# Five raw weight buffers in place of three, with a DMA scratch of 1 KB in place of 16 KB

## The chip, the cores and the metric

The kernel runs on one Trainium2 chip, as one program on 8 cores that don't talk to each other. A core has TensorE (matmul), VectorE, ScalarE, GpSimd and SyncE (here a queue that issues DMAs; SP in the profile), SBUF as working memory, PSUM for matmul results, and 16 DMA engines that bring data from HBM. The metric is device time in microseconds (us) of the slowest core, beginning to end of one launch.

## The reference

One trunk layer of a streaming encoder over 512 tokens of width 2048, in fp32:

```
h = RMSNorm(x)
q_a, k_a, v_a, q_b, k_b, v_b = split(h @ w_in)
o_a = sliding-window attention with sinks and rotary (16 heads, 4 key heads)
o_b = stick-breaking attention (16 heads, strictly causal)
x += (sigmoid(gate_a) * (o_a @ w_branch_a) + sigmoid(gate_b) * (o_b @ w_branch_b)) @ w_out
x += CrossAttention(RMSNorm(x), RMSNorm(mem)) @ w_xo        (4 heads, 256 memory tokens)
x += (silu(f @ w_g) * (f @ w_u)) @ w_down,  f = RMSNorm(x)
return RMSNorm(x)
```

All weights are read once. The gates come from h as well (`h @ w_gate + b_gate`).

## The kernel before

**Tiling.** Each core computes 64 of the 512 tokens and reads the whole weight set, since every token needs all of it; keys and values of the second mixer it computes for all 512. The weights are laid out as 248 units of 1 MB, 128 partitions by 2048 fp32 words, in the order in which TensorE uses them (`STREAM`): first eight "v" and eight "k" units (heavy: many matmuls each) between 52 light units of `kv_a`, `q_a`, `q_b` and `gate` (units 0 to 67, called the first part), then `branch_a`, `branch_b` with the memory units `mem` behind some of them, `out`, `x_q`, `x_out`, eleven rounds of four `ffn_gate` and four `ffn_up` units, and `down`.

**A unit's way.** SP loads the unit into a raw buffer (L442 to L456). ScalarE copies it, rounded to fp32r, into a slot `w_hi` (L576). VectorE subtracts that from the raw one and writes the rest to `w_lo` (L827). TensorE multiplies with both parts, which keeps fp32 accuracy. The raw buffer is free again when the subtraction is done (`lo_done`), the `w_hi` and `w_lo` slot when TensorE is done with the unit (`unit_done`). There are three slots of `w_hi` and `w_lo`, four after the first part.

**Raw buffers.** `RAW_SLOTS` buffers rotate from the start. Two more (`late_raw`), which lie over h of the first part's end, join at unit 74, and two more at units 119 and 120 of the stream (`RAW_LATE`). Each new one waits for the matmuls that last read the memory under it: unit 67 for the first pair, the end of `x_q` and of memory unit 7 for the second. So there are 3, then 5, then 7 buffers. The loads of x (four blocks, `x_in`, ahead of v units 0 to 3) and of the memory tokens (two blocks, `mem_in`, ahead of units 77 and 80) go through the same buffers (`ARRIVALS`). At each arrival the plan takes the buffer whose last content came longest ago, and SP waits for that content's last reader: `lo_done` for a unit, h's low part and the squares for a block of x, the low part and GpSimd's squares for a block of memory. SP issues in the order of the stream, so a wait holds back everything behind it; after unit 10 it also waits for the rotary angles and loads two masks, and after unit 76 it loads the core's own x.

**Order on the engines.** ScalarE and VectorE run through `ARRIVALS` in the same order. Between units they run stages (norms, attention heads, turns of the results), each put by hand some turns behind the matmuls that it needs (`STAGES`, `RUN_BEFORE`). GpSimd sums the squares of x, adds gate biases, and squares and adds up the two memory blocks (`mem_part`, L507 to L515) after the first part; VectorE makes the memory's low part in loops of eight instructions (L1063).

Of the kernel before, what the change touches and what calls it, by code (L numbers as in the profile page):

```python
# [19 lines left out]
CORES = 8  # L20
# [132 lines left out]

RAW_SLOTS = 3
RAW_LATE = [(FIRST_LATE + 6, H_FREE), (FIRST_LATE + 6, H_FREE)]
RAW_LATE += [(TURN["mem", 7] + 8, end_of("x_q", 0)), (TURN["mem", 7] + 9, TURN["mem", 7])]
RAW_SLOT, RAW_BEFORE, RAW_USE = [], [], []
last_in = [-1] * RAW_SLOTS  # L160
used, in_parts = ([0] * (RAW_SLOTS + len(RAW_LATE)) for _ in range(2))
for n, arrival in enumerate(ARRIVALS):
# [73 lines left out]
def build(nc, w, xT, xOwn, memT, params, rope_const, pos, sb_bias, swa_bias, out):  # L236
# [3 lines left out]
    with ctx:  # L240
        def sb(name, shape, dt=F32, stack=ctx):
            return stack.enter_context(nc.sbuf_tensor(name, shape, dt))

        def sem(name):
            return ctx.enter_context(nc.semaphore(name))
# [58 lines left out]

        raw = [sb(f"raw{n}", [P, UK * BW]) for n in range(RAW_SLOTS)] + late_raw
        w_hi = [sb(f"w_hi{n}", [P, UK * BW], F32R) for n in range(SLOTS)] + late_hi
# [35 lines left out]

        raw_in = [sem(f"raw_in{n}") for n in range(RAW_SLOTS + len(RAW_LATE))]
        part_in = [[sem(f"part_in{n}_{b}") for b in range(NB)] for n in range(len(IN_PARTS))]
# [72 lines left out]
        def _(sp_):  # L417
            sp_.dma_start(pos_t[:, 0:P].bitcast(I32), pos).then_inc(pos_in, 16)
            for n, (kind, i) in enumerate(ARRIVALS):
                before = RAW_BEFORE[n]  # L420
                if before is not None:
# [8 lines left out]
                    else:  # L430
                        sp_.wait_ge(lo_done, at_ + 1)
                elif RAW_SLOT[n] >= RAW_SLOTS:

                    sp_.wait_ge(unit_done, RAW_LATE[RAW_SLOT[n] - RAW_SLOTS][1] + 1)
                dst = raw[RAW_SLOT[n]]
# [997 lines left out]
```

## Time and profile before

| | us |
|---|---|
| median of 3 runs | 934.68 |
| lowest run | 934.01 |
| profiled execution, span of the slowest core (core 6) | 933.4 |
| spans of the eight cores | 924.2 to 933.4 |
| TensorE matmul busy | 780.0 (84%) |
| VectorE busy | 698.6 (75%) |
| ScalarE busy | 592.2 (63%) |
| GpSimd busy | 91.9 (10%) |
| HBM read | 267.32 MB, 287 GB/s over the span |

The profiled execution has no other time than its span; the timed runs' lowest and median lie 0.6 and 1.3 us over it. Busy shares are means over stages with different limits, so the stages have to be read apart. Even cores span 930.5 to 933.4 us, odd ones 924.2 to 928.8.

### The profile page before, as it was taken

The numbers are of one execution on the slowest core, as the hardware profiler recorded it, in microseconds if no ns is written. First come the engines' busy times: TensorE is split into PE (matmuls) and PEld (weight loads), VectorE is DVE, ScalarE is ACT, GpSimd is POOL, SyncE is SP. The second block draws the span as 40 slices with busy tenths as digits, with TensorE's granted clock in tenths as the row PEclk, the third lists the DMA queues.
The fourth block names the chain that finished last, engine by engine and source line by source line (L and its number), as shares of the span: only waits on it lengthen the run. The fifth ranks groups of instructions, "written<-read, shape, count | busy, mean of one in ns | idle before, by whom it ended". The sixth has DMA issues, their size and how long they took to land.

```text
span 933.4 us, 8893 instructions; the slowest of 8 cores (924.2 to 933.4 us)
## 1 busy us (share of the span) xinstructions
PE 780.0 (84%) x3422; PEld 615.1 (66%) x3422; DVE 698.6 (75%) x511; ACT 592.2 (63%) x503; POOL 91.9 (10%) x87
## 2 busy tenths in 40 slices
PE   5999998999999985598997898777777777777766
PEld 4777887878888864486785676566565555555544
DVE  3577668677776777987873788877778777778877
ACT  4756564556555678366764587677677667665664
POOL 3340002000000005301120500000000000000000
PEclk9999999999999998799997889999999999899998
DMA  7667885757777778599998689999999999999994
GB/s 189 227 222 280 265 275 205 253 221 234 256 258 244 251 233 304 208 323 330 341 341 303 226 268 334 341 351 325 342 344 345 322 343 343 338 331 341 344 323 180
DMA packets 41514, 268.43 MB, mean 288 GB/s; under 512 B 4864, under 2 KB 5632, under 8 KB 9984
## 3 DMA queue, kind: packets, MB, share of 16 engines
q1 hardware_dynamic: 41184, 267.80, 84.7%
q8 instruction: 27, 0.44, 0.2%
q14 instruction: 15, 0.12, 0.0%
q10 hardware_dynamic: 288, 0.06, 0.0%
HBM read 267.32 MB, written 0.52 MB: 287 GB/s over the span
## 4 chain that ended last, share of the span: by engine, by line
DMA 30%; PE 28%; DVE 18%; ACT 13%; issue 8%; POOL 1%; SPq 1%; ACTq 0%; DVEq 0%; POOLq 0%
DMA raw<-w_stream 17%; DMA late_raw<-w_stream 12%; DVE w_lo L827 10%; ACT w_hi L576 9%; PE light_ps L1207 6%; PE light_ps L1208 5%; PE heavy_ps L1136 3%; PE heavy_ps L1138 3%; PE heavy_ps L1137 3%; DVE late_lo L827 2%; DVE mem_both L1063 2%; PE heavy_ps L1119 1%; DMA raw<-x_t 1%; PE heavy_ps L1121 1%; PE heavy_ps L1120 1%
## 5 line engine op out<-in xcount | busy, mean ns | idle before, releaser
L827 DVE TENSOR_TENSOR w_lo<-raw,w_hi 128x2048 fp32r<-128x2048 f32 (+1 forms) x143 | 312.5, 2194 | 131.2 <-ACT w_hi L576 130.9
L576 ACT ACTIVATE w_hi<-raw 128x2048 fp32r<-128x2048 f32 (+1 forms) x143 | 256.1, 1803 | 142.0 <-PE light_ps L1208 75.0
L827 DVE TENSOR_TENSOR w_lo<-late_raw,w_hi 128x2048 fp32r<-128x2048 f32 (+1 forms) x78 | 157.8, 2045 | 36.6 <-ACT w_hi L576 36.6
L1207 PE MATMUL light_ps<-w_hi,act 128*128 128x512 f32 x312 | 134.3, 431 | 51.9 <-DVE w_lo L827 49.7
L576 ACT ACTIVATE w_hi<-late_raw 128x2048 fp32r<-128x2048 f32 (+1 forms) x78 | 133.1, 1712 | 40.0 <-DMA late_raw<-w_stream 37.0
L1208 PE MATMUL light_ps<-w_lo,act 128*128 128x512 f32 x312 | 128.1, 410 | 0.0
L1207 PEld LDWEIGHTS light_ps<-w_hi,act 128*128 128x128 f32 x312 | 61.6, 197 | 79.5 <-DVE w_lo L827 65.2
L1207 PE MATMUL light_ps<-w_hi,h 128*128 128x512 f32 x192 | 76.1, 396 | 2.6 <-DVE w_lo L827 2.6
L1207 PE MATMUL light_ps<-w_hi,hidden 128*128 128x512 f32 x132 | 57.7, 437 | 23.5 <-DVE w_lo L827 23.4
L1208 PE MATMUL light_ps<-w_lo,h 128*128 128x512 f32 x192 | 75.0, 390 | 0.0
L1208 PEld LDWEIGHTS light_ps<-w_lo,act 128*128 128x128 f32 x312 | 61.9, 198 | 11.6
L1226 PEld LDWEIGHTS after_ps<-both,y 128*128 128x128 f32 x440 | 61.1, 204 | 12.6 <-issue 8.0
L1226 PE MATMUL after_ps<-both,y 128*128 128x64 f32 x440 | 59.1, 281 | 6.7 <-ACT y L576 6.5
L1119 PE MATMUL heavy_ps<-w_hi,h 128*128 128x512 f32 x128 | 51.6, 403 | 15.1 <-DVE w_lo L827 14.4
L561 POOL TENSOR_TENSOR t<-x,par 128x256 f32<-128x256 f32 x12 | 13.9, 1160 | 510.2 <-DVE x L827 481.3
L827 DVE TENSOR_TENSOR late_lo<-late_raw,late_hi 128x2048 fp32r<-128x2048 f32 x25 | 57.6, 2303 | 8.4 <-ACT late_hi L576 8.4
L1136 PE MATMUL heavy_ps<-h,w_hi 128*128 128x512 f32 x128 | 54.7, 428 | 1.9 <-DVE v L858 1.9
L1208 PE MATMUL light_ps<-w_lo,hidden 128*128 128x512 f32 x132 | 55.1, 417 | 0.0
L576 ACT ACTIVATE late_hi<-late_raw 128x2048 fp32r<-128x2048 f32 x25 | 47.8, 1912 | 11.1 <-DMA late_raw<-w_stream 10.4
L1207 PEld LDWEIGHTS light_ps<-w_hi,hidden 128*128 128x128 f32 x132 | 26.9, 204 | 37.8 <-DVE w_lo L827 32.4
L827 DVE TENSOR_TENSOR late_lo<-raw,late_hi 128x2048 fp32r<-128x2048 f32 (+1 forms) x23 | 46.0, 2010 | 6.8 <-ACT late_hi L576 6.7
L1138 PE MATMUL heavy_ps<-h,w_lo 128*128 128x512 f32 x128 | 50.8, 397 | 0.0
(229 smaller groups left out, 1305.6 us busy)
## 6 DMA issues: line engine op xcount, KB each, us to landing
raw<-w_stream SPq DMA_DIRECT2D x150, 1024.0 KB, 8.1
late_raw<-w_stream SPq DMA_DIRECT2D x91, 1024.0 KB, 16.3
raw<-w_stream SPq DMA_DIRECT2D x16, 256.0 KB, 8.2
raw<-x_t SPq DMA_DIRECT2D x3, 1024.0 KB, 6.1
late_raw<-w_stream SPq DMA_DIRECT2D x12, 256.0 KB, 16.3
raw<-mem_t SPq DMA_DIRECT2D x2, 1024.0 KB, 11.0
raw<-x_t SPq DMA_DIRECT2D x4, 256.0 KB, 8.2
x<-x_own SPq DMA_DIRECT2D x1, 512.0 KB, 15.6
```

Of the source, the lines that this page charges most:

```text
L561: nc.gpsimd.tensor_tensor(t[:, tiles_, :], x[:, tiles_, :], over_tokens(gain + NB * n, NB), ALU.mult).then_inc(gained, 1)
L576: return nc.scalar.activation(dst, src, ACT.Copy, **kw)
L827: return nc.vector.tensor_tensor(dst, a, b, op)
L1063: nc.vector.scalar_tensor_tensor(mem_both[:, 1, m, :], src[:, NM * k:NM * (k + 1)], par[:, G_MEM + m:G_MEM + m + 1], f(mem_both[:, 0, m, : ...
L1119: mm(dst, at_h, hi, start=k == 0, stop=False)
L1120: mm(dst, at_h, lo, start=False, stop=False)
L1136: mm(dst, hi, h_high(k), start=k == 0, stop=False)
L1137: mm(dst, hi, h_low(k), start=False, stop=False)
L1138: last = mm(dst, lo, h_high(k), start=False, stop=k == KT - 1)
L1207: mm(dst, tokens, hi, start=k == 0, stop=False)
L1208: last = mm(dst, tokens, lo, start=False, stop=k == end)
L1226: last = mm(dst[:, T * b:T * (b + 1)], y[i % 2][:, P * b:P * (b + 1)], both[:], start=True, stop=True)
```

## The change

The number of raw buffers that rotate from the start goes from three to five, so there are 5, then 7, then 9. Each takes 8 KB of each partition. The program is built with a dynamic DMA scratch of 1 KB a partition in place of the default 16 KB, which gives the room. The plan (`RAW_SLOT`, `RAW_BEFORE`) is worked out anew by the same rule, so a load waits for a release two arrivals earlier in the rotation; the late buffers still join at units 74, 75, 119 and 120. No instruction of ScalarE, VectorE, GpSimd or TensorE is added, removed or moved.

```diff
-RAW_SLOTS = 3
+RAW_SLOTS = 5
...
-    nc = bacc.Bacc("TRN2", target_bir_lowering=False, num_devices=CORES)
+    nc = bacc.Bacc("TRN2", target_bir_lowering=False, num_devices=CORES, dynamic_dma_scratch_size=1024)
```

## Rows read from the trace of the kernel before

**Rows 1.** Windows of core 6: length, each engine's busy us, PEclk, DMA share, GB/s.
```profile
0.00:70.00 70.00, 55.62 (x234) 44.66 (x234) 40.51 (x51) 38.97 (x42) 27.86 (x23) 1.00 0.67 213
70.00:338.00 268.00, 260.18 (x1214) 211.16 (x1213) 194.77 (x149) 158.30 (x145) 10.04 (x9) 0.99 0.72 248
338.00:400.00 62.00, 39.32 (x179) 31.68 (x180) 53.48 (x47) 40.32 (x48) 20.04 (x11) 0.81 0.78 255
400.00:490.00 90.00, 85.22 (x399) 70.77 (x398) 71.34 (x49) 62.21 (x47) 15.39 (x20) 0.98 0.99 335
490.00:545.00 55.00, 42.81 (x173) 32.97 (x173) 31.96 (x30) 31.40 (x38) 15.39 (x20) 0.78 0.73 251
545.00:905.00 360.00, 279.62 (x1161) 210.83 (x1160) 285.08 (x160) 246.35 (x166) 1.47 (x2) 0.95 1.00 339
```

**Rows 2.** Waits of SP's queue: us in total, times, longest us.
```profile
SPq L456 <- DVE w_lo L827: 622.9, 189, 10.3
```

**Rows 3.** Chain of waits after 545 us: start, us, what.
```profile
601.76 1.92 ACT w_hi L576
...
800.40 1.92 ACT w_hi L576
```

**Rows 4.** The page: DMA queues, and DMA issues with median us to landing.
```profile
q1 hardware_dynamic: 41184, 267.80, 84.7%
...
raw<-x_t SPq DMA_DIRECT2D x3, 1024.0 KB, 6.1
```

**Rows 5.** Timeline of SP's queue, 541 to 545: start, us, line, what.
```profile
541.50 0.33 SPq L456 DMA_DIRECT2D late_raw<-w_stream  x1
```

**Rows 6.** Timeline of SP's queue, 17 to 33 us.
```profile
17.91 0.33 SPq L449 DMA_DIRECT2D raw<-x_t  x1
```

**Rows 7.** Instruction groups of TensorE, core 6, 20 to 60: busy, mean ns, idle before.
```profile
L1119 PE MATMUL heavy_ps<-w_hi,h 128*128 128x512 f32 x41 | 16.3, 397 | 3.5 <-DVE w_lo L827 3.5
```

**Rows 8.** Timeline of VectorE, core 6, 320 to 329 (units 67, 68).
```profile
320.64 2.29 DVE L827 TENSOR_TENSOR w_lo<-raw,w_hi 128x2048 fp32r<-128x2048 f32 x1 [1.41 <-ACT w_hi L576]
...
326.08 2.29 DVE L827 TENSOR_TENSOR w_lo<-raw,w_hi 128x2048 fp32r<-128x2048 f32 x1 [2.43 <-ACT w_hi L576]
```

**Rows 9.** Timeline of VectorE, core 3 (units 67 and 75).
```profile
315.92 2.29 DVE L827 TENSOR_TENSOR w_lo<-raw,w_hi 128x2048 fp32r<-128x2048 f32 x1 [1.34 <-ACT w_hi L576]
...
353.82 5.56 DVE L827 TENSOR_TENSOR late_lo<-late_raw,late_hi 128x2048 fp32r<-128x2048 f32 x1 [1.02 <-ACT late_hi L576]
```

**Rows 10.** Timeline of SP's queue, core 6, 338 to 392.
```profile
338.06 0.33 SPq L456 DMA_DIRECT2D raw<-w_stream  x1
...
380.64 3.06 SPq L456 DMA_DIRECT2D raw<-w_stream  x2
```

**Rows 11.** Timeline of GpSimd, core 6: first memory block's multiply.
```profile
360.96 3.60 POOL L507 TENSOR_TENSOR kv_x<-raw 128x2048 f32<-128x2048 f32 x1 [13.45 <-DMA raw<-mem_t]
```

**Rows 12.** Timeline of VectorE, core 6, 351 to 391.
```profile
352.20 2.29 DVE L827 TENSOR_TENSOR w_lo<-raw,w_hi 128x2048 fp32r<-128x2048 f32 x1 [5.38 <-ACT w_hi L576]
...
363.34 3.37 DVE L827 TENSOR_TENSOR w_lo<-raw,w_hi 128x2048 fp32r<-128x2048 f32 x1 [1.52 <-ACT w_hi L576]
366.63 13.98 DVE L1063 SCALAR_TENSOR_TENSOR mem_both<-raw,par,mem_both 128x256 fp32r<-128x256 f32 x8
...
388.00 3.24 DVE L1063 SCALAR_TENSOR_TENSOR mem_both<-raw,par,mem_both 128x256 fp32r<-128x256 f32 x8
```

**Rows 13.** Timeline of TensorE, core 6, 415 to 426.
```profile
424.77 0.79 PE L1207 MATMUL light_ps<-w_hi,act 128*128 128x512 f32 x1 [3.41 <-DVE w_lo L827]
```

**Rows 14.** Timeline of TensorE, core 3, the same unit.
```profile
417.89 0.50 PE L1207 MATMUL light_ps<-w_hi,act 128*128 128x512 f32 x1 [1.13 <-DVE w_lo L827]
```

**Rows 15.** Timeline of ScalarE, core 6, before the scores of the cross-attention.
```profile
488.53 1.92 ACT L576 ACTIVATE w_hi<-late_raw 128x2048 fp32r<-128x2048 f32 x1 [1.60 <-DMA late_raw<-w_stream]
```

**Rows 16.** Spans of two cores and their mean granted clock.
```profile
core 5: 928.8 us, clock 0.959
core 6: 933.4 us, clock 0.947
```

## The prediction, made before the changed kernel was timed

> **What bounds the kernel now.** I read the windows by stage first [rows 1]. The reader is to see that the limit changes along the way. From 70 to 338 us TensorE is busy 260.2 of 268 us while the DMA engines are busy 0.72 of the time: the matmuls set the pace and loads wait for buffers. From 338 to 400 TensorE falls to 39.3 of 62 us and VectorE is busy 53.5: VectorE sets the pace. From 400 to 490 both TensorE (85.2 of 90) and DMA (0.99) are full. From 490 to 545, cross-attention and the two norms, nothing is full and DMA drops to 0.73. From 545 to 905 DMA is at 1.00 and 339 GB/s, while VectorE, the next engine, has 285.1 of 360 us: loads set the pace.
>
> The queue's own waits come next [rows 2]: SP stood 622.9 us, 189 times, for a subtraction w_lo. A buffer is free when its unit's low part is made, so in most of the run the number of raw buffers is what holds SP back. Where loads set the pace this costs nothing; it costs where the stream stood still shortly before it became the limit.
>
> Last, the chain of waits in that long stretch [rows 3]. Two of its ScalarE copies, the same one of the round of eight units (four gate, four up) and eight rounds apart, start at 601.76 and 800.40: 198.64 us for 64 units, 3.10 us a unit. 1.05 MB at 339 GB/s [rows 1] gives the same.
>
> **The change, part by part.** The scratch: 267.80 MB go through one hardware queue, SP's [rows 4], and the source has no DMA issued by GpSimd. I cost the smaller scratch at nothing; a loss is not excluded, but nothing in the trace would carry it. No instruction, byte or order of work is added or removed: 2 of the buffers are new, so each load of the stream may be issued when the buffer two releases earlier falls free. Four places follow.
>
> *Refill before the long stretch: 6.2 us.* The last time that the load queue runs dry is at 541.50, when the subtraction of unit 120 frees a buffer and SP issues unit 127's load, seven units on [rows 5]. With nine buffers in rotation there the same release issues unit 129, two units further. From there DMA is at 1.00 to 905 [rows 1], so the end comes two transfers earlier: 2 x 3.10 = 6.2 us. It needs the consumers to be able to take the larger backlog; VectorE's 285.1 of 360 us leaves them a fifth. Bounds: 0, if the consumers can't catch up, and 6.2. SP's wait for the end of memory unit 7, ahead of unit 120's load, now also stands in front of the loads of units 121 and 122, which have free buffers; both follow at once, and ScalarE comes to them only after unit 120, whose low part is done at 541.50 [rows 5], so I cost it at nothing; without that cover it would be the transfers themselves, 6.2 us.
>
> *Start: 3.5 us on the slowest cores.* The second block of x is issued at 17.91 [rows 6], only when the first has been squared, since all three buffers are taken. With five, it and unit 2 go out right behind the first three transfers. TensorE's stops between 20 and 60 us, all ended by a subtraction whose data came late, sum to 3.5 us [rows 7]. They should go, and the stretch behind them is TensorE's, so the shift lasts. Core 3, whose loads came sooner, ends unit 67's subtraction 4.7 us before core 6 (315.92 against 320.64) [rows 8, 9]. Bounds 0 and 4.7; I take the row's 3.5. SP's wait for the rotary angles after unit 10 is reached earlier and hides behind five buffers full of units 6 to 10: nothing.
>
> *Memory block, 338 to 400: 2.5 us.* Unit 73's load is issued at 338.06, when unit 70 is done [rows 10]. With five buffers it waits for unit 68, done at 326.08 + 2.29 = 328.4 [rows 8]. At 6.1 us for a lone load [rows 4] and 3.10 for each behind it, units 73 to 76, the half-size own x and the first memory block land by 328.4 + 6.1 + 3 x 3.10 + 1.55 + 3.10 = 348.5. GpSimd's squares of it, which now start at 360.96 on its landing [rows 11], start there. While GpSimd runs, VectorE stands: the same loop of eight takes 13.98 us beside it and 3.24 without, a w_lo 3.37 instead of 2.29 [rows 12]. Started at 348.5, the first multiply, 3.60 us [rows 11], falls into the 5.38 us that VectorE idles before 352.20, where now it covers only the 1.52 us idle before 363.34 [rows 12]: 3.60 - 1.52 = 2.1 us, and a little for the adds behind. I take 2.5. Bounds: a loss of 3.3, if it holds one more subtraction as on core 3 (5.56 for 2.29) [rows 9], and a gain of 10.7 (13.98 - 3.24), if all of it is out of the loop's way. The value lies near the low bound because most of the adds, and the second block, still meet busy VectorE. The Trainium skill (SBUF — State Buffer, "Who interferes with whom") has a VectorE instruction with two SBUF inputs and a GpSimd one that reads SBUF exclude each other for a whole instruction. The trace agrees (13.98 against 3.24), and by that rule only GpSimd time that falls into VectorE's idle time is saved, up to 3.6 us; by the row of the free loop alone it would be 10.7.
>
> *400 to 490: 3.5 us on core 6, 1 on the faster ones.* SP issues unit 80's load only at 380.64, when the memory loop has freed a buffer [rows 10]; with two more buffers units 80 and 81 are in by then. TensorE's stop of 3.41 us before 424.77 is 1.13 on core 3, whose loads were ahead: 2.3 us [rows 13, 14]. A ScalarE wait of 1.60 us for a load, in front of the copy that the scores need [rows 15], goes too. 2.3 + 1.6 = 3.9; I take 3.5, bounds 0 and 5.0 (both waits whole).
>
> **The sum.** Core 6: 6.2 + 3.5 + 2.5 + 3.5 = 15.7, from its span 933.4 to 917.7 [rows 16]. Core 5 at 928.8, taken to be like core 3 without the stops at the start, gets 6.2 + 2.5 + 1 = 9.7: 919.1. The slowest core decides: 918 in span. The median 934.68 stands 1.3 over the profiled span; with that, **919 us**, 1.7% faster.
>
> **Rivals.** *More of the memory block is freed (24%).* If GpSimd is through with the first block before VectorE's loop begins, the loop costs nearer 3.24 than 13.98. For it: of GpSimd's 20.0 us in this stretch [rows 1] the first block's half, begun at 348.5, would end near 358.5, ahead of the loop's 366.63 [rows 12]. Against it: the second block isn't issued before unit 74's subtraction and may meet the loop in the first one's place. Price 8 in place of 2.5: 913 (908 to 916).
>
> *The refill alone (13%).* The gains before 490 are lost again, as the chain of attention heads, not loads, ends the waits at 338 to 360 (VectorE's 5.38 us idle is ended by ScalarE [rows 12]). 934.7 - 6.2 = 928.5 (923 to 931).
>
> *Bandwidth, nothing gained (5%).* DMA reads at 339 GB/s in the long stretch whatever waits in the queue; if transfers in flight at once slow one another and the partner core, deeper queues bring nothing, and the scratch neither: 934 (931 to 936). Against it: DMA shares of 0.67 to 0.78 before 400 and 0.73 before 545 [rows 1]. The Trainium skill (DMA: Bandwidth & Descriptors, "Where 436 GB/s comes from") says that loads from HBM end at about 358 GB/s a core. The 339 GB/s of the long stretch lie near it; 213 to 255 before 400 do not, so there the rule leaves room.
>
> *Slower (6%).* GpSimd's squares move into the subtractions of units 73 to 76, which lie on the chain through ScalarE, VectorE and TensorE, and each is held as on core 3, 5.56 for 2.29 us: 4 x 3.27 = 13.1, while the memory loop still meets the second block. It decides when the first block lands after about 352, when VectorE's idle time is over. 934.7 + 13.1 - 6.2 - 3.5 = 938 (936 to 953).
>
> **Numbers.** 52% for the forecast (916 to 923). Its median is 919; 910 to 929 leaves out about 4% below and 15% above. A measurement of this kernel can tell about 2% from no change: under 916.0 lie the first rival and 2% of the forecast, 0.26; over 953.4 lies 0.02; 0.72 between.
>
> **What would show it.** Right: no TensorE stop by w_lo between 20 and 60 us; the second x block issued before 12 us; GpSimd's first memory multiply before 352; the release that now issues unit 127 issues unit 129; DMA at 1.00 from about 530 to 890; still 3.10 us a unit. Wrong: w_lo over 4 us at 345 to 360; a dry queue after 545; a unit costing over 3.15 us in the long stretch; the end set by an odd core with none of the earlier gains.

## The result and the profile after

The changed kernel takes 920.6 us (median of 4 runs, 920.05 to 922.53). The ratio to the kernel before is 0.9852, 95% interval [0.9822, 0.9881]: 1.5% faster. 919 was forecast. The ratio leaves out executions in which one die was held back at a lower clock. In two later series the same kernel came to 0.9893 [0.9795, 0.9991] and 0.9868 [0.9853, 0.9883]. A ratio is always to the kernel before in the same series.

The profiled execution's slowest core spans 920.7 us, against 933.4 before. The cores of the changed kernel:

```profile
core 5: 920.7 us, clock 0.952
core 6: 914.2 us, clock 0.952
```

The slowest core is now core 5, not core 6 [rows 16]. In the four timed runs it is core 5, 1, 7 and 5. The windows of core 6, with the columns of [rows 1]:

```profile
0.00:70.00 70.00, 58.33 (x250) 47.32 (x250) 48.35 (x55) 42.24 (x47) 31.20 (x23) 1.00 0.86 262
338.00:400.00 62.00, 43.11 (x212) 35.43 (x211) 56.39 (x49) 43.86 (x50) 24.34 (x11) 0.86 0.82 267
400.00:490.00 90.00, 84.03 (x390) 68.08 (x389) 69.96 (x49) 59.41 (x49) 15.37 (x20) 0.98 1.00 339
490.00:545.00 55.00, 46.68 (x217) 37.60 (x216) 39.20 (x29) 37.56 (x38) 15.51 (x20) 0.91 0.90 296
545.00:905.00 360.00, 280.34 (x1147) 210.89 (x1146) 287.46 (x175) 247.63 (x177) 2.32 (x3) 0.94 0.98 332
```

Read the DMA share, the second last column: 0.67 has become 0.86 at the start and 0.73 has become 0.90 in the stretch ahead of the long one. Those are the places where the load queue used to stand still. The 400 to 490 row was full before and is full now.

To see where the time came from, the span is cut at six events that every core has, each read from the timelines and counted from the core's own first instruction: the end of unit 67's subtraction, the first matmul of memory unit 0, the first matmul of the cross-attention's scores, the end of unit 120's subtraction, the landing of unit 190, and the last instruction. The table gives what each stretch became shorter by, in us (a minus means longer).

| stretch | core 6: forecast, measured | core 5: forecast, measured | mean of 8 cores |
|---|---|---|---|
| start to unit 67 (the start) | 3.5, 3.8 | 0, 0.1 | 1.8 |
| to memory unit 0 (memory block) | 2.5, 3.8 | 2.5, 2.4 | 3.0 |
| to the scores (400 to 490) | 3.5, 4.6 | 1, 1.7 | 2.9 |
| to unit 120 | 0, 2.7 | 0, -2.1 | -0.5 |
| to unit 190's landing (refill) | 6.2, 7.9 | 6.2, 6.0 | 6.5 |
| to the end | 0, -3.6 | 0, 0.0 | -1.6 |
| sum | 15.7, 19.2 | 9.7, 8.1 | 12.1 |

**The refill.** SP's queue on core 6 around the release that issued unit 127 before, then the subtraction that gives it, unit 120's:

```profile
518.51 8.48 SPq L456 DMA_DIRECT2D late_raw<-w_stream  x2
```
```profile
524.35 2.29 DVE L827 TENSOR_TENSOR w_lo<-late_raw,w_hi 128x2048 fp32r<-128x2048 f32 x1 [1.38 <-ACT w_hi L576]
```

The subtraction ends at 526.64. SP's row joins two issues: unit 128's at 518.51, and one that ends at 526.99, so that it began at 526.67, when unit 120 was done. This second one is unit 129's. The same release issued unit 127 before [rows 5]: two units further, as forecast.

**The start.** The second block of x is issued at 8.77 us instead of 17.91 [rows 6], and of TensorE's 3.5 us of stops between 20 and 60 us [rows 7] 0.5 are left:

```profile
8.77 0.67 SPq L449 DMA_DIRECT2D raw<-x_t  x1
```
```profile
L1119 PE MATMUL heavy_ps<-w_hi,h 128*128 128x512 f32 x46 | 18.0, 392 | 0.5 <-DVE w_lo L827 0.5
```

**The memory block.** GpSimd and VectorE of core 6; L507 and L510 are GpSimd's squares and adds of a block, L1063 is VectorE's loop of eight:

```profile
346.37 3.60 POOL L507 TENSOR_TENSOR kv_x<-raw 128x2048 f32<-128x2048 f32 x1 [2.67 <-DMA raw<-mem_t]
350.05 10.31 POOL L510 TENSOR_TENSOR kv_x<-kv_x 128x1024 f32<-128x1024 f32 x3
362.15 4.27 POOL L507 TENSOR_TENSOR kv_x<-late_raw 128x2048 f32<-128x2048 f32 x1 [1.33 <-DMA late_raw<-mem_t]
366.50 4.68 POOL L510 TENSOR_TENSOR kv_x<-kv_x 128x1024 f32<-128x1024 f32 x3
```
```profile
348.40 3.72 DVE L827 TENSOR_TENSOR w_lo<-raw,w_hi 128x2048 fp32r<-128x2048 f32 x1 [5.38 <-ACT w_hi L576]
352.86 3.63 DVE L827 TENSOR_TENSOR w_lo<-late_raw,w_hi 128x2048 fp32r<-128x2048 f32 x1
356.41 3.35 DVE L827 TENSOR_TENSOR late_lo<-late_raw,late_hi 128x2048 fp32r<-128x2048 f32 x1
362.88 10.63 DVE L1063 SCALAR_TENSOR_TENSOR mem_both<-raw,par,mem_both 128x256 fp32r<-128x256 f32 x8
380.38 3.25 DVE L1063 SCALAR_TENSOR_TENSOR mem_both<-late_raw,par,mem_both 128x256 fp32r<-128x256 f32 x8
```

The first multiply starts at 346.37 instead of 360.96 [rows 11], 2.0 us of it while VectorE is idle. The adds behind it then meet the subtractions of units 73 to 75: 3.72, 3.63 and 3.35 us in place of 2.29, and the adds take GpSimd 10.31 us there. The loop takes 10.63 us instead of 13.98 [rows 12], and what it meets now is the second block, from 362.15 on. Beside the loop GpSimd loses nothing: its adds take 4.68 us there, and 4.66 is the least in any profile here. So the collision moved and shrank a little; it did not go.

**400 to 490.** TensorE's stop of 3.41 us [rows 13] is the 1.13 that core 3 had [rows 14], and ScalarE's 1.60 us wait for a load ahead of the scores [rows 15] is gone:

```profile
414.88 0.50 PE L1207 MATMUL light_ps<-w_hi,act 128*128 128x512 f32 x1 [1.13 <-DVE w_lo L827]
```
```profile
476.23 1.92 ACT L576 ACTIVATE w_hi<-raw 128x2048 fp32r<-128x2048 f32 x1 [0.18 <-PE heavy_ps L1154]
```

### The profile page after: what moved, and what is told of

Its sections match the earlier page's. It is cut to its first block, busy times and chain, and to the rows that moved or that the text cites. A ratio compares the mean times of both kernels' runs of the same rounds, so it can differ in the third digit from the quotient of the medians.

```text
span 920.7 us, 8893 instructions; the slowest of 8 cores (911.8 to 920.7 us)
## 1 busy us (share of the span) xinstructions
PE 776.5 (84%) x3422; PEld 611.5 (66%) x3422; DVE 699.3 (76%) x511; ACT 589.8 (64%) x503; POOL 100.4 (11%) x87
## 4 chain that ended last, share of the span: by engine, by line
PE 40%; DMA 28%; DVE 17%; ACT 9%; issue 4%; SPq 2%; POOL 0%; ACTq 0%; DVEq 0%; POOLq 0%
DMA raw<-w_stream 19%; DVE w_lo L827 10%; DMA late_raw<-w_stream 9%; PE light_ps L1207 7%; PE light_ps L1208 6%; ACT w_hi L576 5%; PE heavy_ps L1136 3%; DVE late_lo L827 3%; PE heavy_ps L1119 3%; PE heavy_ps L1138 3%; PE heavy_ps L1137 3%; PE heavy_ps L1121 3%; PE heavy_ps L1120 3%; PE heavy_ps L1152 2%; PE heavy_ps L1154 2%
## 5 line engine op out<-in xcount | busy, mean ns | idle before, releaser
L827 DVE TENSOR_TENSOR w_lo<-raw,w_hi 128x2048 fp32r<-128x2048 f32 (+1 forms) x162 | 348.7, 2164 | 124.8 <-ACT w_hi L576 124.5
L576 ACT ACTIVATE w_hi<-raw 128x2048 fp32r<-128x2048 f32 (+1 forms) x162 | 286.2, 1783 | 129.4 <-PE light_ps L1208 84.2
L1207 PE MATMUL light_ps<-w_hi,act 128*128 128x512 f32 x312 | 132.7, 425 | 46.9 <-DVE w_lo L827 44.8
L827 DVE TENSOR_TENSOR w_lo<-late_raw,w_hi 128x2048 fp32r<-128x2048 f32 (+1 forms) x59 | 122.8, 2094 | 34.4 <-ACT w_hi L576 34.2
L576 ACT ACTIVATE w_hi<-late_raw 128x2048 fp32r<-128x2048 f32 (+1 forms) x59 | 101.9, 1736 | 33.4 <-DMA late_raw<-w_stream 28.3
L827 DVE TENSOR_TENSOR late_lo<-raw,late_hi 128x2048 fp32r<-128x2048 f32 (+1 forms) x30 | 62.0, 2074 | 7.3 <-ACT late_hi L576 7.2
L1119 PE MATMUL heavy_ps<-w_hi,h 128*128 128x512 f32 x128 | 51.7, 404 | 11.6 <-DVE w_lo L827 10.9
L576 ACT ACTIVATE late_hi<-raw 128x2048 fp32r<-128x2048 f32 (+1 forms) x30 | 52.2, 1742 | 9.6 <-DMA raw<-w_stream 9.4
L1121 PE MATMUL heavy_ps<-w_hi,h 128*128 128x512 f32 x128 | 50.9, 397 | 0.0
L1120 PE MATMUL heavy_ps<-w_lo,h 128*128 128x512 f32 x128 | 50.8, 397 | 0.0
## 6 DMA issues: line engine op xcount, KB each, us to landing
late_raw<-w_stream SPq DMA_DIRECT2D x8, 256.0 KB, 15.7
```

The lines of the kernel that those rows point to most:

```text
L576: return nc.scalar.activation(dst, src, ACT.Copy, **kw)
L827: return nc.vector.tensor_tensor(dst, a, b, op)
L1119: mm(dst, at_h, hi, start=k == 0, stop=False)
L1120: mm(dst, at_h, lo, start=False, stop=False)
L1121: last = mm(dst, at_l, hi, start=False, stop=k == KT - 1)
L1207: mm(dst, tokens, hi, start=k == 0, stop=False)
```

## Experiments

The stretches of every profile, mean over the eight cores, in us. Read down a column: a kernel that undoes one part of the change loses that part's stretch and keeps the others. The first two rows are one series, runs 1 to 4 the next, then runs 5 to 8, runs 9 to 11, and run 12; the kernel before was timed in each, but only the first has its profile. The same kernel's stretches differ between series by up to 4.5 us (unit 120 to 190 of the changed kernel: 196.9, 201.4, 198.9), so a stretch is compared within its series where it can be.

| kernel | start | to mem 0 | to scores | to 120 | to 190 | to end | sum |
|---|---|---|---|---|---|---|---|
| before | 320.5 | 75.9 | 96.3 | 42.8 | 203.4 | 189.7 | 928.6 |
| changed, first series | 318.7 | 72.9 | 93.4 | 43.3 | 196.9 | 191.3 | 916.5 |
| scratch alone | 322.5 | 76.0 | 96.1 | 42.7 | 203.7 | 190.9 | 931.9 |
| refill alone | 321.8 | 76.3 | 96.7 | 43.1 | 197.6 | 191.3 | 926.8 |
| no refill | 318.9 | 72.7 | 93.8 | 43.3 | 206.5 | 192.3 | 927.5 |
| late start | 322.3 | 72.6 | 93.4 | 43.1 | 197.6 | 191.3 | 920.3 |
| changed, second series | 318.9 | 73.0 | 94.5 | 43.0 | 201.4 | 191.4 | 922.2 |
| few squares | 319.3 | 63.9 | 94.1 | 42.5 | 200.0 | 191.7 | 911.5 |
| whole tail | 318.9 | 72.7 | 95.6 | 42.9 | 200.6 | 195.0 | 925.7 |
| eleven | 318.9 | 72.6 | 94.0 | 43.2 | 194.8 | 192.0 | 915.5 |
| changed, third series | 319.1 | 72.5 | 94.5 | 42.2 | 198.9 | 192.2 | 919.4 |
| memory, fewer buffers | 319.3 | 74.0 | 95.1 | 42.7 | 200.3 | 192.2 | 923.6 |
| early squares | 318.6 | 76.1 | 95.1 | 42.0 | 200.8 | 192.5 | 925.1 |
| eleven, again | 335.0 | 73.1 | 101.0 | 43.9 | 191.4 | 190.2 | 934.6 |

**1. The scratch alone.**

```diff
-RAW_SLOTS = 5
+RAW_SLOTS = 3
```

> The scratch goes to 1 KB, the raw buffers stay three (then 5, then 7). Theory (the time came from the buffers alone; all stream loads go through SP's queue and none is issued by GpSimd): ratio to the kernel before 1.000, at most 0.3% either way, the last landing at 912 to 921 us by core as before. Rival (a part of the gain is the scratch's, as the smaller one frees something in the DMA path): ratio 0.995 or less, with shorter times from issue to landing. Rival (a smaller scratch costs): over 1.003.

Ratio 1.0007 [0.9979, 1.0036]. The whole gain is the buffers'; the scratch only makes room. The last landings come at 915 to 923 us, a little later than expected. The Trainium skill (SBUF — State Buffer, "SBUF size: 192, 224, or 256?") calls those 16 KB the room for the descriptors of DMAs that GpSimd issues; this kernel has none, and the run agrees.

**2. The refill alone.** Two buffers are kept closed until unit 119.

```diff
-last_in = [-1] * RAW_SLOTS
+last_in = [-1] * 3 + [UNITS * 2] * (RAW_SLOTS - 3)
...
+    if arrival == ("unit", TURN["mem", 7] + 8):
+        last_in[3:RAW_SLOTS] = [-1] * (RAW_SLOTS - 3)
```

> 1 KB scratch; three buffers rotate from the start and the two extra ones join only at unit 119, so it is 3, then 5, then 9. Nothing before unit 119 differs from the kernel before. Theory (the refill is worth two transfers, 6.2 us, by itself): ratio 0.993 to 0.994, about 929 us against 935; the subtraction of unit 67 ends at 318 to 323 us and the first memory unit's matmul starts at 394 to 399 as before; unit 130 lands 8 to 10 us after the subtraction of unit 120, not 16. Rival (the consumers can't take the larger backlog): 934, ratio 0.999. Rival (the gains before unit 119 are lost again anyway and the refill makes all of it): 920, ratio 0.985.

Ratio 0.9933 [0.9906, 0.9960], in the middle of the forecast. Core 6 from 490 on, to be read against [rows 1]:

```profile
490.00:545.00 55.00, 44.73 (x198) 35.18 (x199) 35.21 (x30) 34.34 (x39) 15.36 (x20) 0.84 0.92 315
```

DMA has 0.92 instead of 0.73 there. Unit 130 lands 8.9 us after unit 120's subtraction (mean), not 15.7, and the table has 197.6 in that stretch where the scratch alone has 203.7; no other stretch of the two differs by more than 0.7. The consumers take the larger backlog.

**3. All but the refill.**

```diff
-RAW_LATE += [(TURN["mem", 7] + 8, end_of("x_q", 0)), (TURN["mem", 7] + 9, TURN["mem", 7])]
```

> 1 KB scratch; five buffers from the start, 7 from unit 74, and no more at units 119 and 120: 5, then 7, then 7. The start and the memory block are those of the changed kernel, the long stretch has the seven buffers of the kernel before. Theory (the parts add up): the time of the changed kernel and 6.2 us: 927, ratio 0.992; unit 130 lands some 16 us after the subtraction of unit 120, the first memory unit's matmul starts at 390 to 393.5. Rival (what is gained before 490 us is lost again): 934 to 935. Rival (seven buffers do as well as nine): 920.6.

Ratio 0.9936 [0.9910, 0.9962]. Parts 2 and 3 are the complements of each other, and together they give 0.0067 + 0.0064 = 1.3%, close to the changed kernel's 1.5% (each of the three is known to 0.3%): the parts add up, and neither the loss of the early gains nor seven buffers doing as well holds. Core 6 keeps DMA at 0.83 from 490 to 545:

```profile
490.00:545.00 55.00, 46.75 (x217) 37.63 (x217) 38.87 (x31) 38.35 (x40) 15.52 (x20) 0.91 0.83 258
```

The refill stretch took 206.5 us here and 203.7 with the scratch alone, both with seven buffers on the same chip. Of these 3 us, 1.0 lie at the refill (unit 130 lands 16.5 us after unit 120's subtraction, not 15.4) and 1.7 in the rate behind it (3.17 us a unit, not 3.14); why is open.

**4. The start as before.** As in 2, but the two buffers open at unit 12.

> 1 KB scratch; three buffers until unit 11, five from unit 12, then 7, then 9. Only the start is that of the kernel before. Theory (the start counts on the cores that are behind there, the even ones, 3.5 us each, and the odd cores set the end): the slowest core stays at 920 to 922 us, ratio 0.985 to 0.987, while the even cores' subtraction of unit 67 ends near 322 instead of 318 to 319 and their last landing comes 2 to 4 us later. Rival (the start's gain reaches the end in full on the slowest core): 924, ratio 0.989. Rival (start lost on all cores and the partner core held as well): over 926.

Ratio 0.9861 [0.9829, 0.9893], which doesn't tell 0.985 from 0.989. The profile says more. The start stretch is 322.3 us (318.5 to 328.7 by core) where run 3 of this series has 318.9 and the changed kernel 318.7 (317.5 to 319.4). The other means stay within 0.7 of the changed kernel's: the mean core carries the 3.6 us to its end, 920.3 against 916.5. So the first rival holds on the mean core, and the theory's split does not: the cores behind are 0, 3, 4, 5 and 7 here, not the even ones, and the slowest is core 4, the one furthest behind at the start. TensorE of core 4 from 20 to 60 us, two lines further down in this kernel, and the matmul that ended its longest stop:

```profile
L1121 PE MATMUL heavy_ps<-w_hi,h 128*128 128x512 f32 x38 | 15.0, 396 | 2.1 <-DVE w_lo L829 2.1
```
```profile
62.51 0.80 PE L1121 MATMUL heavy_ps<-w_hi,h 128*128 128x512 f32 x1 [5.70 <-DVE w_lo L829]
```

The stops are 7.8 us in all, and the granted clock is 0.69 from 60 to 70 us, behind the long one; core 4 is 10 us late. So with three buffers the start differs by core and run: unit 67's subtraction ends at 318.2 to 329.4 us in the four profiles with three (before, runs 1, 2 and 4), and at 317.4 to 321.6 in the nine with five (run 12 left out, for its clock).

Runs 2 and 4 also settle the next two stretches. They differ only in when the two buffers open, at unit 119 or at unit 12, and have 76.3 against 72.6 us to memory unit 0 and 96.7 against 93.4 to the scores. These 3.7 and 3.3 us are the extra buffers', and they come although run 4 is no further ahead at unit 67 (322.3 against 321.8).

**5. The changed kernel again**, as a measure for the next three.

> The changed kernel itself, as the measure for the runs beside it. Every theory: ratio to the kernel before 0.982 to 0.988.

0.9893 [0.9795, 0.9991], a little above what was expected; this series scattered, so its stretches are read beside its ratios.

**6. GpSimd's memory squares cut down.** The kernel leaves the memory's norm incomplete; it is there for the price alone.

```diff
-                nc.gpsimd.tensor_tensor(squares, part, part, ALU.mult).then_inc(mem_squared, 1)
+                nc.gpsimd.tensor_tensor(squares[:, 0, :], part[:, 0, :], part[:, 0, :], ALU.mult).then_inc(mem_squared, 1)
...
-                for width in (4, 2, 1):
-                    link(nc.gpsimd.tensor_tensor(squares[:, 0:width, :], squares[:, 0:width, :],
-                                                 squares[:, width:2 * width, :], ALU.add))
```

> The changed kernel with GpSimd's work on the two memory blocks cut: it squares only the first of each block's eight tiles and adds none of the others, so the memory's norm is left incomplete. This prices what still meets VectorE there. Theory (GpSimd's squares and adds still hold up VectorE, some 3.8 us in the subtractions of units 73 to 75 and some 7 us in the first loop, 10.6 against 3.3 us): the first memory unit's matmul starts 5 to 8 us earlier (384 to 387 instead of 391 to 392), but from 400 us loads set the pace, and of that only what the load queue gains while it is not full reaches the end: 3 to 5 us, ratio to the kernel before 0.980. Rival (all of it reaches the end): 10 us, 0.974. Rival (the stretch behind is bound by loads, nothing reaches the end): 0.985.

Ratio 0.9775 [0.9743, 0.9808]. VectorE of core 6, three lines further up in this kernel:

```profile
349.85 2.29 DVE L824 TENSOR_TENSOR w_lo<-raw,w_hi 128x2048 fp32r<-128x2048 f32 x1 [5.38 <-ACT w_hi L573]
362.64 4.15 DVE L1060 SCALAR_TENSOR_TENSOR mem_both<-raw,par,mem_both 128x256 fp32r<-128x256 f32 x8
```

The loop takes 4.15 us instead of 10.63, and the memory stretch 63.9 instead of 73.0 in the same series: 9.1 us, more than expected. The ratio's interval holds the theory's 0.980 and comes close to the first rival's 0.974, so the stretches have to tell: none behind the memory block is longer by more than 0.3 us, and the sum falls by 10.7. So the 9.1 us reach the end, and the theory's second half is wrong. A DMA share of 1.00 from 400 to 490 does not cap the gain, as the loads there begin earlier too: unit 82's, which waits for the loop, is issued at 366.8 us on core 6 instead of 373.8 in run 5, and unit 110 lands at 464.8 instead of 471.0. By the Trainium skill (SBUF — State Buffer, "Who interferes with whom") a VectorE instruction with two SBUF inputs and a GpSimd one that reads SBUF shut each other out; the loop's 4.15 against 10.63 us and the subtraction's 2.29 against 3.72 agree.

**7. Whole loads at the end.**

```diff
-IN_PARTS = (0, 2, 4, *range(UNITS - 4, UNITS))
+IN_PARTS = (0, 2, 4, UNITS - 1)
```

> The changed kernel with units 244, 245 and 246 loaded whole; only the last unit, 247, still comes in quarters. From the landing of unit 190 to the end the changed kernel takes 1.6 us more than the kernel before (mean of the cores). Theory A (the sixteen quarter loads fill SP's queue: one issue took 7.4 us there and unit 246's first quarter was issued 10.7 us after its buffer was free): with whole loads no issue takes over 1 us before unit 247, the loads of units 244 to 247 land up to 2 us earlier, the end comes 1 to 2 us earlier, ratio to the changed kernel 0.998. Rival B (both cores of a pair now end their streams together, so that none gets the other's share of the memory's rate): no gain, ratio 0.999 to 1.001, with the last landing unchanged. Rival C (quarters let ScalarE and VectorE begin earlier): 1 to 2 us later.

0.9893 [0.9837, 0.9949], no faster than the changed kernel beside it. The last stretch is 195.0 against 191.4. From unit 190's landing to the last landing it takes 179.7 us against 179.6, so the loads come no sooner, and from there to the end 15.3 against 11.8. Rival B holds for the loads, and rival C for the engines, with 3.5 us where 1 to 2 were expected; theory A falls. In the changed kernel SP's queue (core 6) does stand at these issues:

```profile
870.33 16.79 SPq L447 DMA_DIRECT2D late_raw<-w_stream  x8
```

Eight issues over 16.79 us, with ten to twelve loads under way: SP is held, but what is under way keeps the DMA engines fed.

**8. Eleven buffers.** Two more, over memory that is dead after the cross-attention.

```diff
+RAW_LATE += [(TURN["mem", 7] + 15, TURN["mem", 7] + 3), (TURN["mem", 7] + 16, TURN["mem", 7] + 3)]
...
+            over_kv = sb("late_raw4", [P, UK * BW], F32, a)
...
+            late_raw += [over_kv, sb("late_raw5", [P, UK * BW], F32, a)]
```

> The changed kernel with two raw buffers more, over memory that is dead after the cross-attention; they join at units 126 and 127, so the long stretch has eleven. Theory (each buffer is worth a transfer there as long as the load queue ran dry before it; in the changed kernel DMA is at 0.88 to 0.93 from 500 to 550 us, some 4 to 6 us of idle DMA): 3 to 5 us more, ratio to the kernel before 0.980; DMA at 1.00 from about 527; unit 130 lands at 531 to 534 instead of 537. Rival (SP's queue takes no more loads at a time, or the consumers bind): 0.985, with issues that take over 1 us in the long stretch. Rival (the wait of the joining buffers holds SP up): slower than the changed kernel by 1 to 3 us.

0.9799 [0.9772, 0.9826], the best of the kernels that do the whole work. Core 6 of this kernel, then of the changed one:

```profile
500.00:525.00 25.00, 20.30 (x89) 16.18 (x88) 16.95 (x15) 15.10 (x16) 14.17 (x17) 0.86 0.99 319
525.00:550.00 25.00, 22.82 (x98) 17.85 (x98) 21.41 (x14) 20.79 (x16) 1.33 (x4) 0.93 1.00 336
```
```profile
500.00:525.00 25.00, 19.60 (x90) 15.68 (x89) 17.33 (x15) 15.12 (x16) 15.51 (x20) 0.89 0.93 302
525.00:550.00 25.00, 22.29 (x96) 17.35 (x95) 22.44 (x14) 20.79 (x17) 0.00 (x0) 0.93 0.88 277
```

DMA is full from 500 on. Unit 130 lands 6.3 us after unit 120's subtraction (mean) instead of 9.1 to 9.4, so 3 us are gained at the place itself; the refill stretch is 194.8 against 201.4 in the same series and 196.9 in the first. The rest of the difference to 201.4 is the rate behind it, 3.14 us a unit against 3.20 in run 5, and nothing here puts that down to the buffers.

**9. The changed kernel a third time.**

> The changed kernel once more, as the measure for the two runs beside it, since the last series scattered. Every theory: ratio to the kernel before 0.982 to 0.990; mean over the cores: the first memory unit's matmul at 391 to 392 us, the last landing at 904 to 911.

0.9868 [0.9853, 0.9883].

**10. The memory block with fewer buffers for the stream.** The two extra buffers take no unit from 72 to 84. The two memory blocks still go into them: the condition tests `arrival[1]`, which is 0 or 1 for a block.

```diff
-    s = last_in.index(min(last_in))
+    open_ = [q for q in range(len(last_in)) if not (q in (3, 4) and FIRST_LATE + 4 <= arrival[1] < TURN["mem", 1] and n > 12)]
+    s = min(open_, key=lambda q: last_in[q])
```

> The changed kernel, but the two extra buffers take no load from unit 72 until unit 85, so that the memory block has three and then five buffers as in the kernel before; start and long stretch are the changed kernel's. Theory (the extra buffers bring 2.5 to 3 us from 338 to 400 by the earlier memory block, and 1 to 3.5 us from 400 to 490 by the loads of units 80 and 81): mean over the cores, from the subtraction of unit 67 to the first memory unit's matmul 75 to 76 us instead of 73, from there to the scores of the cross-attention 95 to 96 us instead of 93.4; 4 to 5 us of the changed kernel's gain is lost, ratio to the changed kernel 1.004 to 1.005. Rival (these places are set by the attention heads' chain and by GpSimd whatever the loads do): ratio 1.000, both intervals as in the changed kernel.

0.9893 [0.9872, 0.9913] against 0.9868: 0.25%, 2.3 us of 938, with intervals that overlap. The first memory block is not late here. GpSimd of core 6:

```profile
345.72 3.60 POOL L508 TENSOR_TENSOR kv_x<-raw 128x2048 f32<-128x2048 f32 x1 [2.72 <-DMA raw<-mem_t]
```

That is where the changed kernel has it (346.37), and not where the kernel before has it (360.96 [rows 11]). So this run does not bring back the memory block of the kernel before, and that only half of the expected 4 to 5 us was lost says nothing of the old number of buffers; runs 2 and 4 do. The stretch to memory unit 0 is 74.0 us against 72.5. The 95.1 against 94.5 behind it is no loss by the buffers: cores 4 and 5 have 98.1 there at a granted clock of 0.92, the other six 94 on the mean at 0.98 to 1.00.

**11. The squares earlier.** The memory blocks are loaded before units 69 and 70 and squared as soon as unit 67 is done.

```diff
+MEM_LOAD_BEFORE = [FIRST_LATE + 1, FIRST_LATE + 2]
+MEM_SQUARES = end_of("gate", 6) + 3
...
-                if turn == MEM_AFTER:
+                if turn == MEM_SQUARES:
+                    pool.wait_ge(unit_done, H_FREE + 1)
```

> The changed kernel with the two memory blocks loaded before units 69 and 70 instead of 77 and 80, each held in its buffer until VectorE's loop, and GpSimd's squares begun as soon as unit 67 is done, some 321 us, ahead of the last two gate biases. Theory (GpSimd's adds and squares cost what they delay on VectorE where it has no idle time, 345 to 372 us; from 320 to 345 it has some 11 us idle): the first loop takes under 4 us instead of 10.6, the first memory unit's matmul starts 4 to 7 us earlier, ratio to the changed kernel 0.993 to 0.996. Rival (the subtractions of units 69 to 72, now stretched, lie on the chain as well): the same time, or 1 to 3 us more. Rival (two buffers held for 45 us leave three to the stream, and the loads of units 70 to 74 come late): 1 to 5 us more, with ScalarE waiting for a load before 350 us.

0.9907 [0.9892, 0.9922]: 0.4% slower than the changed kernel. VectorE of core 2, then ScalarE:

```profile
326.11 5.48 DVE L836 TENSOR_TENSOR w_lo<-raw,w_hi 128x2048 fp32r<-128x2048 f32 x1 [1.65 <-ACT w_hi L584]
338.17 5.56 DVE L836 TENSOR_TENSOR w_lo<-raw,w_hi 128x2048 fp32r<-128x2048 f32 x1
373.69 3.25 DVE L1073 SCALAR_TENSOR_TENSOR mem_both<-raw,par,mem_both 128x256 fp32r<-128x256 f32 x8
```
```profile
337.68 0.63 ACT L587 ACTIVATE sp<-z 128x512 f32<-128x512 f32 x1 [9.80 <-DVE z L836]
```

The loop is free (3.25 us), but the subtractions before it take 5.48 and 5.56, ScalarE waits 9.80 us for VectorE's part of an attention head, and the loop begins at 373.7 instead of 363.7 (run 9, the same core). ScalarE waits for no load there, so the second rival has no part. The first rival holds, with 3.4 us: VectorE's idle time between 320 and 345 us is idle time on a chain, not room.

**12. Eleven buffers again.**

> The kernel with eleven buffers in the long stretch once more, since the changed kernel beside it scattered in that series. Theory (the two more buffers are worth 3 to 5 us): ratio to the kernel before 0.979 to 0.983, so that its interval stays below the changed kernel's 0.9868 and 0.9852; mean over the cores, unit 130 lands 6 to 7 us after the subtraction of unit 120 instead of 9. Rival (no gain): 0.985 to 0.987, with the landing of unit 190 some 199 us after the subtraction of unit 120 as in the changed kernel of the last series.

0.9886 [0.9846, 0.9925], in neither range. The mean granted clock of TensorE is 0.865 to 0.879 in this profiled execution, where the other series have about 0.95. Core 4, with TensorE busy all the time and a clock of 0.81:

```profile
400.00:490.00 90.00, 89.70 (x374) 75.19 (x373) 70.47 (x53) 58.02 (x46) 12.71 (x14) 0.81 0.99 330
```

Each core's clock is 0.81 for 398 to 457 us here; only cores 4 and 5 of runs 6, 7 and 10 show that value elsewhere, for some 140 us. The kernel before ran beside it at a mean of 0.90 and this kernel at 0.86, so the ratio compares unlike clocks. Unit 67's subtraction ends at 335.0 us (mean) instead of 319. Unit 130 lands 5.8 us after unit 120's subtraction, so the gain at its place is there again. That eleven beat nine in the whole time rests on runs 5 and 8 alone, whose intervals overlap: it is not shown.

## Why the prediction was right, and where it was not

- **Refill** (6.2 forecast): 6.5 on the mean core, 6.0 and 7.9 on cores 5 and 6, 6.1 us alone (run 2 against run 1). The step held in its mechanism: unit 129 at unit 120's release. DMA was to be at 1.00 from about 530; it has 0.88 from 525 to 550 and 1.00 behind that. What was still dry there is what eleven buffers fetched.
- **Scratch** at nothing: held (run 1). Bandwidth as a rival falls: from 545 on a unit still takes 3.13 us on core 6 (units 130 to 190, 187.8 us for 60), as before (187.5).
- **Start** (3.5 on core 6): 3.8, and the stops went from 3.5 to 0.5. What failed is "core 5, no start gain" as a trait of odd cores; runs 1 and 4 have other cores behind. For the core that set the end in this profile it happened to be so.
- **Memory block** (2.5): 2.4 on core 5, 3.8 on core 6. The size held, the mechanism only in part. On core 6 the loop became 3.4 us shorter, by a way that is only half the one reasoned: the first block got out of the loop's way, and the second took its place, which the prediction had named against its rival. On core 5 the first loop became longer, and the gain lies behind it. VectorE's two loops on core 5, before and now:

```profile
363.85 4.90 DVE L1063 SCALAR_TENSOR_TENSOR mem_both<-raw,par,mem_both 128x256 fp32r<-128x256 f32 x8
380.88 5.23 DVE L1063 SCALAR_TENSOR_TENSOR mem_both<-raw,par,mem_both 128x256 fp32r<-128x256 f32 x8
```
```profile
363.75 10.64 DVE L1063 SCALAR_TENSOR_TENSOR mem_both<-raw,par,mem_both 128x256 fp32r<-128x256 f32 x8
381.25 3.25 DVE L1063 SCALAR_TENSOR_TENSOR mem_both<-late_raw,par,mem_both 128x256 fp32r<-128x256 f32 x8
```

From the first loop's end to the second 6.9 us pass in place of 12.1, as GpSimd is through with the second block by then; the prediction counted no gain there. That core 5 got 2.4 of the 2.5 us forecast is therefore luck. The rival with more of the memory block freed counted on 5.5 us more than the forecast; run 6 shows 9 us of GpSimd's work still there, which this change did not free. The slower rival's subtractions did stretch, to 3.7 us and not to 5.56, and VectorE's idle time, 2.6 us of waits for ScalarE that are gone, covered most of it.
- **400 to 490** (3.5 and 1): 4.6 and 1.7. Both waits went as named, and runs 2 and 4 put the stretch down to the extra buffers.
- **Left out of the sum:** the stretch from the scores to unit 120 (+2.7 on core 6, -2.1 on core 5, -0.5 on the mean), and the last one. The first goes with the granted clock. Core 5 in this stretch, before and now; the third value from the end is the clock:

```profile
489.60:532.20 42.60, 34.70 (x153) 26.80 (x154) 23.02 (x23) 23.24 (x30) 15.51 (x20) 0.86 0.82 267
```
```profile
485.40:530.10 44.70, 37.45 (x150) 28.92 (x151) 24.13 (x23) 23.45 (x30) 15.36 (x20) 0.77 0.91 289
```

Core 6 went the other way, from 44.8 us at 0.77 to 42.1 at 0.87. Over all profiles but run 12, the 20 cores with 0.77 there take 44.7 or 44.8 us, and the 78 with 0.82 to 0.90 take 41.8 to 42.9 (the six cores that drop to 0.81 left out). Both values come with and without the change, so this is not the buffers' doing. In the last stretch core 6 lost 3.6 us after unit 190. Before, its last loads came at up to 404 GB/s, behind a dip to 160, the partner core 7 having had its last landing at 912.4; slices of 2.1 us from 850:

```profile
GB/s 335 367 355 339 312 316 332 375 359 320 378 332 355 339 343 312 351 336 355 363 339 343 328 316 324 394 357 234 160 390 404 393 378 75 0 0 0 4 186 64
```

Now both end together, at 902.5 and 904.3, and that help is gone. The Trainium skill (HBM Reference, "Specifications (TRN2)") has the two cores of a pair share the memory's rate, and the row agrees. In all kept profiles together there are 16 pairs in which one core lands unit 190 at least 5 us behind its partner; in all 16 it takes less time from there to its last landing, 1.0 to 5.7 us and 3.0 on the mean. Among cores that are no pair that holds in 80 of 102 cases, with 1.4 us. No run took the partner away, and that the two cores begin together is taken, not shown; so the cause is argued. As far as it holds, a core behind its partner gets some time back by itself, and bringing it level is worth less than its lag. The mean core's 1.6 us can't be put down to the buffers: with the scratch alone this stretch is 190.9 too, against 189.7 before.
- **The slowest core** was to be core 5 at 919.1 or core 6 at 917.7; it is core 5 at 920.7. Core 5's 1.6 us short are the 2.1 lost between the scores and unit 120, where its clock was the lower one. The total came within 2 us of the forecast with most stages as reasoned; that the two stretches left out cost core 5 no more than 2.1 us is luck.

## What to carry to other kernels

More buffers are worth up to one transfer each where the load queue ran dry shortly before loads become the limit: 6 us for the first two here, 3 us at the place for two more. Count from the last dry release, and look whether DMA is full right behind it, for if not, a further buffer can still pay. When a run is to take a change back in one place, look in its trace whether it did. Add up the gains stage by stage on the core that will be slowest after the change, not on the one that is slowest now. Idle time of an engine is room for another engine's interference only if the engine is not idle because the chain through it is waiting.

## What the runs showed of the hardware

Where GpSimd's adds meet VectorE's subtractions both sides lose: three adds took 10.31 us against 4.68, a subtraction up to 5.56 against 2.29. Where they meet the loop of eight short instructions only VectorE loses: 10.63 us against 3.25, with the adds at 4.68. With ten and more loads under way an issue on SP's queue stood for microseconds (eight issues in 16.79 us) without the loads landing later (179.6 us from unit 190 to the last landing, against 179.7 with whole loads). The stretch from the cross-attention's scores to unit 120 took 44.7 us where the granted clock was 0.77 and 41.8 to 42.9 where it was 0.82 or more. The mean granted clock was 0.87 in one series, where the others had 0.95, with 398 to 457 us of each core at 0.81.
